# Sparse attention: query rotation and u times z on GpSimd, PSUM copies on VectorE

**Trace summary.** One profiled execution on the slowest core, in us unless ns is written; L12 is line 12 of the kernel. 1 busy time (PEld: TensorE's weight loads), 2 busy tenths in 40 slices (PEclk: granted clock), 3 DMA queues, 4 the chain that ended last, 5 costly groups with the idle time before them and its releaser, 6 DMA issues. The chain is left out here.

```text
span 3305.8 us, 44327 instructions
## 1 busy us (share of the span) xinstructions
PE 3046.1 (92%) x16273; PEld 2492.3 (75%) x16273; DVE 2085.4 (63%) x3778; ACT 1402.9 (42%) x2758; POOL 1165.6 (35%) x1251
## 2 busy tenths in 40 slices
PE   5899989989999999798999999998889898999999
PEld 3578867756787667587887887788877788788777
DVE  7899965687997757676772014678857687211343
ACT  2366466234763751335663211455434553221231
POOL 2237421331562225421004242244543444424331
PEclk9999999999999999899999999999999899999999
DMA  6322334531234244410002114123231332412431
GB/s 237 115 73 80 109 112 121 190 131 34 80 99 140 90 147 134 123 39 1 1 11 93 48 55 142 40 62 89 68 116 48 75 86 73 159 48 103 152 105 39
DMA packets 228314, 303.14 MB, mean 92 GB/s; under 512 B 41055, under 2 KB 142175, under 8 KB 225921
## 3 DMA queue, kind: packets, MB, share of 16 engines
q1 hardware_dynamic: 216578, 279.33, 28.0%
q10 hardware_dynamic: 11520, 20.98, 1.7%
HBM read 241.91 MB, written 58.33 MB: 91 GB/s over the span
## 5 line engine op out<-in xcount | busy, mean ns | idle before, releaser
L877 PE MATMUL psum<-qs,hT 128*128 128x512 f32 x1344 | 308.5, 391 | 6.6 <-POOL qs L962 6.1
L877 PEld LDWEIGHTS psum<-qs,hT 128*128 128x128 f32 x1344 | 252.7, 189 | 62.4 <-issue 5.3
L2583 PE MATMUL psum<-bhsn,bringn 128*128 128x512 f32 x1056 | 241.0, 389 | 2.4 <-DVE bhsn L2665 1.5
L2583 PE MATMUL psum<-bhsa,bringa 128*128 128x512 f32 x1056 | 240.1, 389 | 3.1 <-POOL bringa L2644 3.1
L2583 PEld LDWEIGHTS psum<-bhsn,bringn 128*128 128x128 f32 x1056 | 197.9, 188 | 45.0 <-DVE bmixn L2705 2.2
L2583 PEld LDWEIGHTS psum<-bhsa,bringa 128*128 128x128 f32 x1056 | 198.1, 188 | 44.6 <-issue 3.5
L2962 PE MATMUL psum<-hTs,cws 128*128 128x512 f32 x960 | 229.3, 395 | 0.0
L2962 PEld LDWEIGHTS psum<-hTs,cws 128*128 128x128 f32 x960 | 178.9, 189 | 36.2
L1709 PE MATMUL psum<-w_out,oys 128*128 128x512 f32 x768 | 181.1, 398 | 9.4 <-POOL oys L1782 4.8
L1042 DVE TENSOR_SCALAR_CACHE_REDUCE junk<-score,cand 128x384 uint8<-128x384 f32 x248 | 186.8, 810 | 2.2
L1709 PEld LDWEIGHTS psum<-w_out,oys 128*128 128x128 f32 x768 | 146.5, 192 | 44.0 <-POOL oys L1782 7.1
(11 more groups left out here) (557 smaller groups left out, 7162.6 us busy)
## 6 DMA issues: line engine op xcount, KB each, us to landing
stg<-in_w_in SPq DMA_DIRECT2D x96, 256.0 KB, 2.7
score<-in_w_ada SPq DMA_DIRECT2D x32, 512.0 KB, 4.2
pj<-ptmp ACTq DMA_DIRECT2D x64, 256.0 KB, 2.2
dlb<-blocks SPq DMA_DIRECT2D x32, 512.0 KB
dlb<-in_w_in SPq DMA_DIRECT2D x20, 512.0 KB, 4.0
wa<-in_w_ada SPq DMA_DIRECT2D x8, 1024.0 KB, 10.6
ostg<-in_w_out SPq DMA_DIRECT2D x16, 512.0 KB, 6.0
x<-ozb SPq DMA_DIRECT2D x16, 512.0 KB, 3.0
```

Source lines behind the costliest of these rows:

```text
L877: mm = pe.matmul(bank(m), lhs, rhs, start=(kc == 0 and x == 0), stop=(kc == KC - 1 and x == 2))
L2583: mm = pe.matmul(ps[:, m, :], w[:, a, fs], h, start=(j == 0 and x == 0), stop=(j == KC - 1 and x == 2))
```

**Starting point.**

| what | value |
|---|---|
| median of 3 runs | 3312.0 us (3308.2 to 3312.25) |
| the profiled execution | 3307.63 us, span 3305.8 us |
| TensorE busy | 3046.1 us (92%) |
| VectorE busy | 2085.4 us (63%) |
| ScalarE busy | 1402.9 us (42%) |
| GpSimd busy | 1165.6 us (35%) |

**Reference program.**

```python
def spatial_gating_unit(u, v, g_v, b_v, w_s, b_s):
    vn = layer_norm(v, g_v, b_v).reshape(bn, s // CHUNK, CHUNK, A_GROUPS, A_GDIM)
    w_m = jnp.where(causal[None], w_s, jnp.zeros_like(w_s))
    mixed = jnp.einsum('gts,bcsgd->bctgd', w_m, vn) + b_s.T[:, :, None]
    return u * mixed.reshape(bn, s, A_WIDTH)
...
    y_a = jax.nn.silu(z_a) * spatial_gating_unit(u, v, v_norm_g, v_norm_b, w_spatial, b_spatial)
    q = apply_rope(q.reshape(bn, s, B_HEADS, HEAD_DIM), cq, sq)
    k = apply_rope(k, cos, sin)
...
    y_b = jax.nn.silu(z_b) * sparse_attention(q, k, val, q_idx, k_idx, w_idx)
    y = jnp.concatenate([y_a, y_b], axis=-1) @ w_out
```

**Modification.**

- The rotation of query tiles 2 to 7 and its cast to the high part go from VectorE to GpSimd; tiles 0 and 1 stay on VectorE.
- The product u z goes from VectorE to GpSimd: for the first half two products in the second tile and two after the scaling of v in the third, for the second half all four after the scaling of v in the sixth tile.
- Copies out of PSUM of turned query tiles 2 to 7 (two each) and of turned mixed values (one each) go from ScalarE to VectorE. So does the second of the two copies of turned exponentials, for odd steps of the sixth and seventh tile.
- The mix over positions is issued after odd instead of even heads, one step later.
- The copies are counted with two semaphores, one for each engine, and waits on them are written through two helpers.

```diff
         def mix_after(n):
             i, hd = divmod(n, HEADS)
-            return (i // 3 - 1, hd // 2) if i in (3, 6) and hd % 2 == 0 else None
+            return (i // 3 - 1, hd // 2) if i in (3, 6) and hd % 2 else None
...
+        def second_on_vector(n):
+
+            return n // HEADS in (5, 6) and n % 2 == 1
...
+        def kept(eng, u):
+
+            eng.wait_ge(s_pTv if on_vector[u] else s_pT, on_vector[0:u + 1].count(on_vector[u]))
...
         @block.gpsimd
         def _(pool):
+            link = chainer(pool, s_pc)
...
+            def rotate(m):
+                pool.wait_ge(s_q[m % 2], 16 * (m // 2 + 1))
+                src = gq[m % 2][:, :].rearrange("p (h a d) -> p h a d", h=HEADS, a=2)
+                cos, sin = k.rope[:, 0, TILE[m]], k.rope[:, 1, TILE[m]]
+                pool.tensor_tensor(cosq[:, :, :, :], src, bc(cos, 1, HEADS), ALU.mult)
+                for a in range(2):
+                    ins = pool.tensor_tensor(sinq[:, :, a, :], src[:, :, 1 - a, :], bc(sin[:, a], 1, HEADS), ALU.mult)
+                link(ins)
+                link(pool.tensor_tensor(src, cosq[:, :, :, :], sinq[:, :, :, :], ALU.add))
+                pool.wait_ge(s_T, q_turn(m - 2) + 2)
+                pool.tensor_copy(sq[m % 2][:, :, 0, :].bitcast(F32R),
+                                 gq[m % 2][:, :].rearrange("p (h d) -> p h d", h=HEADS)).then_inc(s_hi, 1)
+
+            def times_z(b, j):
+                m = VT * b + j
+                pool.wait_ge(s_u, 16 * (b + 1))
+                pool.wait_ge(s_za[m % 2], 16 * (m // 2 + 1))
+                pool.tensor_tensor(uz[:, j, :], uz[:, j, :], za[m % 2][:, :], ALU.mult).then_inc(s_uz, 1)
...
             for i in range(NT):
                 if i + 2 < NT:
+                    rotate(i + 2)
                     low(i + 2)
                 if i in (1, 4):
                     variance(i // 3)
+                if i == 1:
+                    for j in range(2):
+                        times_z(0, j)
                 if i in (2, 5):
                     for j in range(VT):
                         scale_v(VT * (i // 3) + j)
+                    for j in range(2 if i == 2 else 0, VT):
+                        times_z(i // 3, j)
...
+            def keep_second(n):
+                v = n // GH
+                part = parts(n // HEADS)[1]
+                m = len(part)
+                if v >= 2:
+                    dve.wait_ge(s_pv, v - 1)
+                src = turned(turn_at[n] + 1)
+                dve.tensor_copy(pT[v % 2][:, part[0]:part[0] + m, n % 2, n % GH // 2, :], src[:, 0:m]).then_inc(s_pTv, 1)
...
                 if n + AHEAD < N:
                     mask(n + AHEAD)
+                if second_on_vector(n):
+                    keep_second(n)
+                if q_after(n) is not None:
+                    keep_q(q_after(n))
+                if y_after(n) is not None:
+                    keep_y(y_after(n))
                 if n % GH == GH - 1:
                     invert(n // GH)
...
-                if i + 2 < NT and hd == 0:
-                    rope_products(i + 2)
-                if i + 2 < NT and hd == 1:
-                    rope_sum(i + 2)
...
-                if i in (2, 5) and hd >= 4:
-                    times_z(i // 3, hd - 4)
```

More of the change, by code:

```diff
@@ L1142, in stage_attend @@
             "z_times_values", "y_b", "dve_chain"))
-        s_in, s_hi, s_lo, s_mv, s_rstd, s_vc, s_vg, s_vn, s_uz, s_wm, s_mix, s_pow = (k.sem(n) for n in (
+        s_in, s_hi, s_lo, s_mv, s_rstd, s_vc, s_vg, s_vn, s_uz, s_wm, s_mix, s_pow, s_pc, s_pTv = (k.sem(n) for n in (
             "inputs", "q_hi", "q_lo", "mean_var", "rstd", "v_centred", "v_scaled", "v_normed", "u_times_z", "w_masked",
-            "mixed", "power"))
+            "mixed", "power", "pool_chain", "turned_kept_by_vector"))
         s_q = [k.sem(f"q_loaded{i}") for i in range(2)]
@@ L1173, in stage_attend, with kept_before @@
             turn_at.append(extra_at[n] + (2 if q_after(n) is not None else 0) + (1 if y_after(n) is not None else 0))
+        def second_on_vector(n):
+            return n // HEADS in (5, 6) and n % 2 == 1
+        on_vector = [False] * turn_at[N]
+        for n in range(N):
+            if second_on_vector(n):
+                on_vector[turn_at[n] + 1] = True
+            for u in range(extra_at[n], turn_at[n + 1]):
+                on_vector[u] = True
+        def kept(eng, u):
+            eng.wait_ge(s_pTv if on_vector[u] else s_pT, on_vector[0:u + 1].count(on_vector[u]))
+        def kept_before(eng, u):
+            for late in (False, True):
+                count = on_vector[0:u].count(late)
+                if count:
+                    eng.wait_ge(s_pTv if late else s_pT, count)
         def q_turn(m):
@@ L1215, in store_a @@
             def store_a(m):
-                sp.wait_ge(s_pT, y_turn(m) + 1)
+                kept(sp, y_turn(m))
                 sp.dma_start(t["yTd"][:, 0:4, m * P:(m + 1) * P], ya[m % VT][:, :, :]).then_inc(s_ast[m % 2], 16)
@@ L1280, in scores @@
                 if hd == 0:
-                    pe.wait_ge(s_pT, q_turn(p) + 2)
+                    kept(pe, q_turn(p) + 1)
                 if n >= 2:
@@ L1292, in turn @@
                 if u >= 2:
-                    pe.wait_ge(s_pT, u - 1)
+                    kept(pe, u - 2)
                 for j in range(len(tiles)):
@@ L1339, in values @@
                     inverse_rows(v)
-                    pe.wait_ge(s_pT, turn_at[GH * v + 3] + len(parts(v // 2)))
+                    kept_before(pe, turn_at[GH * v + 3] + len(parts(v // 2)))
                 for kb in range(slot * (i + 1) // VALUE_SLOTS, (slot + 1) * (i + 1) // VALUE_SLOTS):
@@ L1390, in keep_probs @@
                     m = len(part)
+                    if on_vector[turn_at[n] + q]:
+                        continue
                     src = turned(turn_at[n] + q)
@@ L1398, in keep_q @@
                     act.activation(h.qs[:, 4 * q:4 * q + 4, TILE[m] * P:(TILE[m] + 1) * P], src, ACT.Copy).then_inc(s_pT, 1)
[L1400 to L1404, removed]
             keep_q(0)
@@ L1471, in rope_sum @@
                 link(dve.tensor_tensor(src, cosq[:, :, :, :], sinq[:, :, :, :], ALU.add))
-                if m >= 2:
-                    dve.wait_ge(s_T, q_turn(m - 2) + 2)
                 dve.tensor_copy(sq[m % 2][:, :, 0, :].bitcast(F32R),
@@ L1487, in mask, with turned, keep_q, keep_y @@
                                          mn[:, n:n + 1]).then_inc(s_msk, 1)
+            def turned(u):
+                dve.wait_ge(s_T, u + 1)
+                return ps[:, 4 + u % 2, :].rearrange("p (b q) -> p b q", b=4)
+            def keep_second(n):
[6 more added lines that the diff above has]
+                dve.tensor_copy(pT[v % 2][:, part[0]:part[0] + m, n % 2, n % GH // 2, :], src[:, 0:m]).then_inc(s_pTv, 1)
+            def keep_q(m):
+                for q in range(2):
+                    src = turned(q_turn(m) + q)
+                    dve.tensor_copy(h.qs[:, 4 * q:4 * q + 4, TILE[m] * P:(TILE[m] + 1) * P], src).then_inc(s_pTv, 1)
+            def keep_y(m):
+                src = turned(y_turn(m))
+                if m >= VT:
+                    dve.wait_ge(s_ast[m % 2], 16 * ((m - VT) // 2 + 1))
+                dve.tensor_copy(ya[m % VT][:, :, :], src).then_inc(s_pTv, 1)
             def invert(v):
@@ L1528, in centre @@
                                   ALU.subtract, ALU.mult).then_inc(s_vc, 1)
[L1530 to L1534, removed]
             rope_products(0)
@@ L1572, in stage_attend @@
         following.s_pv, following.values = s_pv, N // GH
-        following.s_y, following.s_pT, following.turns = s_y, s_pT, turn_at[N]
+        following.s_y, following.s_pT, following.turns = s_y, s_pT, on_vector.count(False)
+        following.s_pTv, following.turns_on_vector = s_pTv, on_vector.count(True)
 class OutputAhead:
@@ L1716, in _ @@
             pe.wait_ge(begun.s_pT, begun.turns)
+            pe.wait_ge(begun.s_pTv, begun.turns_on_vector)
             pe.wait_ge(begun.s_y, begun.values)
```

**Forecast.** TensorE was taken as close to full in the two attention stages, with VectorE binding for a while. Two layers of 6 us won minus 3 given back made 6 us less: 3306 us, range 3296 to 3317.

**Effect.** New time over old: 1.0020, so close to no change.

| kernel | median | ratio to the kernel before, 95% interval |
|---|---|---|
| before, same runs | 3308.5 us (17 runs, 3305.38 to 3315.84) | |
| changed | 3314.79 us (17 runs, 3308.76 to 3321.53) | 1.0020 (1.0014 to 1.0027) |

The change makes the kernel slower by 0.2%, some 6.6 us of 3308.5. The profiled execution of the changed kernel took 3313.36 us with a span of 3311.5 us.

What follows compares the result with a forecast made beforehand.

Steps and rivals of the forecast that it cites:

- The size of the relief: Attention stages: VectorE loses some 24 us and takes 16 us of copies, relieved by about 8 us a layer, ScalarE by 16.
- The gain: Attention stages: about half of TensorE's idle time, at most 12.8 us a layer, is won: 6 us a layer.
- GpSimd's late chain: Third tile, first mix: scaled v ready near 482 us, TensorE waits about 2 us; 3 us a layer given back.
- The rival named for a slower end: Late GpSimd chain also delays next rotated query tile and VectorE's masks: 9 us a layer against 6 won, 3318 us; slower 0.19.

**Why the prediction was wrong.**

**The outcome and its cause.** Forecast were 3306 us, 6 less; the kernel took 3314.79 against 3308.5, a ratio of 1.0020 (1.0014 to 1.0027). The cause is the 28 copies a layer out of PSUM that went from ScalarE to VectorE. With all of them back on ScalarE, and the rotation, u z and the later mix as in the changed kernel, it took 3303.26 us, a ratio of 0.9988 (0.9979 to 0.9997). So the move to GpSimd, with the later mix, wins 0.12%, some 4 us, and the copies cost 0.32%, some 10.6 us (the difference of the ratios times 3308; an estimate from the two intervals is 7 to 14). No run separates the later mix from the move to GpSimd.

**The step that failed.** The prediction weighed busy times: VectorE loses 24 us of work and takes 16 us of copies, so it is relieved by 8 us, ScalarE by 16, and half of TensorE's idle time, 6 us a layer, is won. It put no price on where a copy stands. VectorE works its list in order, and the list holds the masks, on which TensorE's scores wait, and the products by z, on which the next inverse rows wait (TensorE's spreading of the inverse sums). A copy in it first waits for TensorE's transposition and then keeps the next mask or product back. TensorE's waits in layer 0 for products by z grew from 4.5 to 6.7 us, and with all copies on ScalarE they were 4.2; its waits for masks stayed as they were, 4.7 and 4.5.

By the traces the copies of mixed values cost 2.4 us a layer. With these eight copies a layer alone back on ScalarE, the stretch from mask 33 to mask 63 (mask n is VectorE's on the scores of step n, of 64) took 83.7 us instead of 84.3, that from mask 63 to the last inverse rows 7.7 instead of 9.5, and the ratio fell from 1.0020 to 1.0007 (0.9999 to 1.0016). The copies of query tiles cost 1.0 us a layer: 34.3 us from mask 10 to mask 28 with them on VectorE, 33.2 with them on ScalarE. Of the 10.6 us this places 6.8; where the rest falls is open. ScalarE's relief was worth little: of TensorE's waits in layer 0 only 4.0 us had been ended by a ScalarE copy, 9.2 us by VectorE.

**The size of the relief.** The prediction took ScalarE's 590 ns. On VectorE a full bank took 686 to 692 ns, so the 28 copies are 18.7 us a layer rather than 16 (12 of 686 ns, 8 of 692, 4 of 688, 4 of 552). The centring of v, which now runs beside GpSimd's work, took 1004 ns instead of 615, 3.1 us a layer more. Over the whole kernel VectorE's busy time fell from 2085.4 to 2081.7 us, 1.9 us a layer and not 8. And relief by itself bought little: with all copies on ScalarE VectorE was busy for 2046.1 us, 39 less than before, and the kernel gained some 4. The Trainium skill, "VectorE: DVE Perf Modes", in its section on the TRN2 errata, gives cycles for a copy from PSUM to SBUF that come to an estimated 658 ns on VectorE and 570 ns on ScalarE for 512 elements; the traces, 686 to 692 and 594, agree in the order and within 6%.

**The gain.** 6 us a layer were expected from a VectorE that is less full. With the rotation and u z on GpSimd and all copies on ScalarE the stage led the kernel before by 5.8 and 6.0 us (layer 0 and layer 1) at mask 29, just ahead of the first mix; at mask 33 it was 0.4 us behind in layer 0 and led by 2.7 in layer 1, and at the last inverse rows it led by 0.2 and 3.4. With the copies on VectorE the lead at mask 29 was 4.8 and 3.6 us, and at the last inverse rows the changed kernel was 3.3 and 1.4 us behind.

**GpSimd's late chain.** GpSimd works through two products u z, a rotation and eight scalings of v ahead of the first mix. It was forecast that the scaled v is ready near 482 us, that TensorE waits about 2 us at the first mix, that VectorE reads the mix near 485, and that 3 us a layer are given back. Scaled v was ready at 481.1 us and the waits were 2.04 and 2.01 us. That these times came so near is in part luck: the chain began 0.9 us late and took 19.5 us instead of 21.4, and VectorE read the mix at 485.05 not because of the last two products u z, which were done by 483.5, but because the mask ahead of it waited until 484.30 for TensorE. GpSimd's extra work was 35.1 us in layer 0, not 45. The stretch from mask 29 to mask 33 took 14.7 and 13.0 us in the changed kernel, and 10.8 us in both layers with the first four u z back on VectorE, where the wait is gone. So the mechanism is there, with 3.9 and 2.2 us on the spot, but it isn't what makes the kernel slower than before: the kernel with all copies on ScalarE has the same wait and is faster. What the wait costs the whole kernel stays open. Rotating the fifth tile before the variance removed it at the mix and stopped VectorE for 3.73 us instead (ratio 1.0036); with the first four u z back on VectorE the ratio was 1.0016 (1.0007 to 1.0025), not to be told from 1.0020.

**The rival named for a slower end**, 3318 us, had a late GpSimd chain that holds back the masks. The direction came, the cause was another: GpSimd's chain held the masks back at the first mix with all copies on ScalarE too, and that kernel is faster than before; VectorE's own copies make the difference. The range of 3296 to 3317 us held the time by luck, since no term of it was for what these copies make TensorE wait; the forecast of a gain was wrong.

**What to carry to other kernels.**

Before work is moved to balance busy times, count which engine's results end the waits of the bound engine: a copy that an otherwise idle engine makes can cost nothing, and the same copy in the list of the engine that feeds the bound one can cost more than its length, since it also waits there for its own input. Split a change that moves work two ways at once: here one half won 4 us and the other lost 10.6. The parts need not add up: the move to GpSimd won some 4 us with the copies on ScalarE, but with the copies on VectorE, where room was short, some 17.5 (ratio 1.0073 without it, 1.0020 with it). And an order on a third engine that is repaired at one reader has to be followed to its next reader, as the variance showed.

**What the runs showed of the hardware.**

- The same wait of TensorE was followed by two clocks. In layer 0 of the changed kernel the granted clock fell to half, the 1.2 GHz level, behind the wait of 2.04 us at the first mix; in layer 1, behind 2.01 us, it stayed at 1.00. Layer 0, in stretches of 2 us (TensorE busy first, the clock third from the end):

```profile
478.00:480.00 2.00, 1.16 (x14) 0.63 (x12) 0.51 (x2) 1.69 (x6) 1.92 (x3) 1.00 0.00 0
480.00:482.00 2.00, 0.80 (x2) 0.68 (x3) 0.00 (x0) 0.00 (x0) 2.00 (x2) 0.84 0.00 0
482.00:484.00 2.00, 2.00 (x7) 1.60 (x5) 0.00 (x0) 0.00 (x0) 2.00 (x3) 0.50 0.00 0
484.00:486.00 2.00, 2.00 (x13) 1.40 (x13) 1.62 (x4) 0.94 (x3) 2.00 (x3) 0.80 0.00 0
```

  Four of the traced kernels have this wait (2.01 to 2.05 us). Behind it the clock fell in five of their eight layers, and the stretch from mask 29 to mask 33 took 14.6 to 14.7 us; in the other three it stayed at 1.00, and the stretch took 13.0 to 13.1 us. So the fall cost about 1.6 us.
- GpSimd and VectorE slow each other. VectorE's 128x512 product took 688 ns in the rotation and 1119 ns in u z, beside GpSimd's scaling of v in the kernel before, but 650 ns where GpSimd was idle (at 542.58 us); the scaling fell from 1442 to 1285 ns when u z had left VectorE (all copies on ScalarE), while VectorE's centring of v, now beside the rotation on GpSimd, rose from 615 to 990 ns. The Trainium skill, "SBUF — State Buffer", in its part on who interferes with whom, says that VectorE's instructions with two SBUF inputs or in a 2-port mode contend with GpSimd for a pair of ports that the two share; the trace agrees that the two slow each other, and no run here shows which port it is.
